# Convolving in PSUM, another order of normalising and gating, and matmuls that nobody reads

### What is the reference?

```python
h = layer_norm(x, ln_in_g, ln_in_b)
z = h @ w_in + b_in
q, k, v, xl, gl = split(z)            # 512 columns each
y_attn = chunk_band_attention(q, k, v, rel_table)
xl = causal_dwconv(xl, lconv_w, lconv_b)      # 4 taps along the tokens
r = sigmoid(blocks(xl) @ w_a + b_a); i = sigmoid(blocks(xl) @ w_x + b_x)
a = exp(-8 * r * softplus(-lam)); u = sqrt(1 - a * a) * (i * xl)
hs[t] = a[t] * hs[t - 1] + u[t]               # a scan over all tokens
y = concat(y_attn, hs * gelu(gl)) @ w_out + b_out
h = layer_norm(ALPHA * h + y, ...)
h = layer_norm(ALPHA * h + conv_gated_ffn(h), ...)
```

### What does the change do?

- The convolution's running sum stays in PSUM: ACT's second step writes the bank of the product in place, DVE's first two taps write it there, and the third writes `xc`. ACT no longer waits for a free `xc`; DVE waits for it ahead of the third tap. PE's `xl_product(s)` waits until unit s - 2 is convolved, in place of evacuated.
- The first product of `gated(s)` is written in place in the gate's bank, and the second takes it from there; the wait for `u_done` stands between them. PE's gates wait for the second product.
- Order: DVE convolves unit 0 ahead of its loop; POOL makes `xc_lo` of units 0 and 1 ahead of the norms of that turn; ACT evacuates units 1, 2 and 3 ahead of normalising (unit 3 after normalising tile 8 and its gates), and where a turn has two gate units it normalises between them. Two of the four last steps of the rates' series move to an earlier place on DVE.
- The low part of job 3 goes from DVE to POOL, ahead of the norm of tile 2. The identity for the transposes is loaded ahead of job 0.
- Matmuls on a tile of zeros (`warm`), whose results are overwritten: 18 at the start of PE, 2, 8 and 4 in the first product, 12 ahead of the third.

The hunks that name the new semaphore are left out, and lines without a change but for one on either side.

```diff
@@ -82,7 +82,7 @@
 
-POOL_JOBS = {JOB_V[1], JOB_V[3], JOB_OUT + 5, JOB_OUT + 7}
+POOL_JOBS = {3, JOB_V[1], JOB_V[3], JOB_OUT + 5, JOB_OUT + 7}
 
@@ -217,6 +217,7 @@
     z = m.at(R_Z, "z", [7, ZP])
+    warm = m.at(R_RING, "warm", [512], F32R)
     raw = m.at(R_RAW, "raw", [RAW_SLOTS, D])
@@ -501,8 +502,8 @@
                 load_x(t)
+            sp.dma_start(ident[:, :], io["ident"]).then_inc(ident_in, 16)
             load_job(0)
-            sp.dma_start(ident[:, :], io["ident"]).then_inc(ident_in, 16)
             load_job(1)
@@ -563,6 +564,7 @@
             g = nc.gpsimd
+            g.memset(f32(warm[:, :]), 0.0).then_inc(warm_set, 1)
             g.memset(minus_half[:, :], -0.5).then_inc(pool_const, 1)
@@ -640,6 +642,8 @@
             done_norm = N0 + len(TILE_OF_BLOCK[1])
+            for j in sorted(POOL_JOBS)[:1]:
+                weights_lo(j)
             norm_of(N0)
@@ -649,13 +653,16 @@
                 xl_head(s)
+                if s < 2:
+                    xc_low(s)
                 for _ in norm_tiles(s):
...
                     input_u(i)
-                xc_low(s)
+                if not (s < 2):
+                    xc_low(s)
                 for i in now[1:]:
@@ -815,10 +822,7 @@
 
-                if s >= 3:
-                    act.wait_ge(xc_lo_done, s - 2)
-                    act.wait_ge(gate_in, s - 2)
-                nc.scalar.activation(xc[s % 3][:, 0:n], bank(2 + s % 2)[:, 0:n], ACT.Identity,
+                nc.scalar.activation(bank(2 + s % 2)[:, 0:n], bank(2 + s % 2)[:, 0:n], ACT.Identity,
                                      scale=col("taps", NA * (CW - 1) + c), bias=conv0[:, late, c:c + 1]
@@ -876,12 +880,23 @@
                     h_high(b, k)
-                for i in gate_units(s):
+                if s == 3:
+                    for _ in norm_tiles(s - 1):
+                        normalise(done_norm)
+                        done_norm += 1
+                for n, i in enumerate(gate_units(s)):
+                    if n:
+                        for _ in norm_tiles(s - 1):
+                            normalise(done_norm)
+                            done_norm += 1
                     gates(i)
-                for _ in norm_tiles(s - 1) if s else ():
+                if s in (1, 2, 3):
+                    xl_evacuate(s)
+                for _ in norm_tiles(s - 1) if s and s != 3 and len(gate_units(s)) < 2 else ():
                     normalise(done_norm)
                     done_norm += 1
-                xl_evacuate(s)
+                if s == 0 or s >= NA:
+                    xl_evacuate(s)
                 if s == 0:
@@ -1070,17 +1085,18 @@
                 n = BLOCKS[b][1]
-                dst = xc[s % 3][:, 0:n]
+                sums, dst = bank(2 + s % 2)[:, 0:n], xc[s % 3][:, 0:n]
+                tap = lambda k, to: v.scalar_tensor_tensor(to, xl[:, s % 2, k:k + n], col("taps", NA * k + c), sums,
+                                                           ALU.mult, ALU.add)
                 dve.wait_ge(xc_in, s + 1)
                 dve.wait_ge(xl_ready, s + 1)
-                for k in range(CW - 1):
-                    if k:
-                        own.wait()
-                    step = v.scalar_tensor_tensor(dst, xl[:, s % 2, k:k + n], col("taps", NA * k + c), dst,
-                                                  ALU.mult, ALU.add)
-                    if k < CW - 2:
-                        own.did(step)
-                step.then_inc(conv_done, 1)
+                for k in range(CW - 2):
+                    own.did(tap(k, sums))
+                    own.wait()
+                if s >= 3:
+                    dve.wait_ge(xc_lo_done, s - 2)
+                    dve.wait_ge(gate_in, s - 2)
+                tap(CW - 2, dst).then_inc(conv_done, 1)
                 dve.wait_ge(conv_done, s + 1)
@@ -1091,13 +1107,12 @@
                 dve.wait_ge(gate_act_done, s + 1)
+                i = bank(6 + s % 2)[:, 0:n]
+                v.scalar_tensor_tensor(i, i, 1.0, xc[s % 3][:, 0:n], ALU.add, ALU.mult).then_inc(gate_in, 1)
+                dve.wait_ge(gate_in, s + 1)
                 if b > 0:
                     dve.wait_ge(u_done, NA * (b - 1) + c + 1)
-                own_inflow = inflow[:, c, 0:n]
-                v.scalar_tensor_tensor(own_inflow, bank(6 + s % 2)[:, 0:n], 1.0, xc[s % 3][:, 0:n],
-                                       ALU.add, ALU.mult).then_inc(gate_in, 1)
-                dve.wait_ge(gate_in, s + 1)
-                v.scalar_tensor_tensor(own_inflow, decay[:, c, 0:n], 1.0, own_inflow, ALU.add, ALU.mult
+                v.scalar_tensor_tensor(inflow[:, c, 0:n], decay[:, c, 0:n], 1.0, i, ALU.add, ALU.mult
                                        ).then_inc(recur_ready, 1)
@@ -1149,7 +1164,7 @@
                 a, a2, acc = soft[:, 2, :], soft[:, 3, :], rate[:, 0, :]
-                for d in (9, 7, 5, 3):
+                for d in (5, 3):
                     chain(v.scalar_tensor_tensor(acc, acc, 1.0 / d, a2, ALU.add, ALU.mult))
@@ -1171,12 +1186,15 @@
                 stats_of(n)
+            for d in (9, 7):
+                chain(v.scalar_tensor_tensor(rate[:, 0, :], rate[:, 0, :], 1.0 / d, soft[:, 3, :], ALU.add, ALU.mult))
             z1 = z_slot(NORM_ORDER[1])
...
             for j in range(4):
-                weights_lo(j)
+                if j not in POOL_JOBS:
+                    weights_lo(j)
                 h_partial(0, 2 * j)
@@ -1185,6 +1203,7 @@
             weights_lo(JOB_GATES)
+            convolve(0)
             for s in range(UNITS):
@@ -1197,7 +1216,8 @@
                     gated(i)
-                convolve(s)
+                if s:
+                    convolve(s)
                 if s in FRONT_JOBS:
@@ -1428,6 +1448,13 @@
         def _(pe):
+            def keep_busy(to, n):
+
+                for _ in range(n):
+                    nc.tensor.matmul(bank(to)[:, :], warm[:, 0:P], warm[:, :], start=True, stop=True)
+
+            pe.wait_ge(warm_set, 1)
+            keep_busy(3, 18)
             pe.wait_ge(ident_in, 16)
@@ -1446,13 +1473,16 @@
                 if s >= 2:
-                    pe.wait_ge(xc_in, s - 1)
+                    if s == 2:
+                        keep_busy(7, 12)
+                    pe.wait_ge(conv_done, s - 1)
                 if s == 0:
...
                     if s == 0 and k % 2 == 0:
+                        keep_busy(3, (0, 2, 8, 4)[k // 2])
                         wait_low(pe, JOB_XL + k // 2)
@@ -1466,7 +1496,7 @@
                 if s >= 2:
-                    pe.wait_ge(gate_in, s - 1)
+                    pe.wait_ge(recur_ready, s - 1)
                 for kind in range(2):
@@ -1501,7 +1531,7 @@
                 elif gr < 4:
-                    pe.wait_ge(xc_in, UNITS)
+                    pe.wait_ge(conv_done, UNITS)
                 elif GROUPS[gr - 4][0] == "g":
```

More of the change, by code:

```diff
@@ L354, in program @@
     (pool_const, soft_act, rates_ready, proj_done, proj_hi, proj_lo, mask_done, q_halo_done, res_row, carried, y_lru_done,
-     valid_done, near_ready, near_split, xc_in, recip_done, down_half, centred, scaled, y0_ready) = map(sem, (
+     valid_done, near_ready, near_split, xc_in, recip_done, down_half, centred, scaled, y0_ready, warm_set) = map(sem, (
         "pool_const", "soft_act", "rates_ready", "proj_done", "proj_hi", "proj_lo", "mask_done", "q_halo_done", "res_row",
-        "carried", "y_lru_done", "valid_done", "near_ready", "near_split", "xc_in", "recip_done", "down_half", "centred", "scaled", "y0_ready"))
+        "carried", "y_lru_done", "valid_done", "near_ready", "near_split", "xc_in", "recip_done", "down_half", "centred", "scaled", "y0_ready", "warm_set"))
     (scored, max_done, exp_done, normed, probs_turned, split_hi, split_lo, halo_copied, attended, out_hi,
```

### What does the profiler show before the change?

One profiled execution on the slowest core, in us unless ns is written; L12 is line 12 of the kernel. 1 busy time (PEld: TensorE's weight loads), 2 busy tenths in 40 slices (PEclk: granted clock), 3 DMA queues, 4 the chain that ended last, 5 costly groups with the idle time before them and its releaser, 6 DMA issues.

```text
span 582.9 us, 8635 instructions; the slowest of 8 cores (576.1 to 582.9 us)
## 1 busy us (share of the span) xinstructions
PE 527.8 (91%) x3183; PEld 478.7 (82%) x3183; DVE 434.3 (75%) x689; ACT 321.4 (55%) x494; POOL 207.7 (36%) x314
## 2 busy tenths in 40 slices
PE   1766999896999999999999999979999999999994
PEld 1755997695878889888889988779999999999993
DVE  5976899997878679741377644669889878888866
ACT  3767888987384766401476640146555565555520
POOL 1332647957453610720364330012122322332212
PEclk9767999898899999999999979979999999999998
DMA  7813071000001525140022063065565656655501
GB/s 221 254 74 109 2 227 63 2 0 1 1 1 42 162 97 182 54 145 1 10 72 73 2 219 106 1 224 182 193 205 199 200 182 180 200 191 167 166 1 73
DMA packets 18656, 65.30 MB, mean 112 GB/s; under 512 B 2211, under 2 KB 2739, under 8 KB 18614
## 3 DMA queue, kind: packets, MB, share of 16 engines
q1 hardware_dynamic: 18614, 64.75, 34.3%
HBM read 63.69 MB, written 1.05 MB: 111 GB/s over the span
## 4 chain that ended last, share of the span: by engine, by line
PE 66%; DVE 12%; POOL 6%; ACT 6%; issue 5%; DMA 3%; SPq 0%; DVEq 0%; POOLq 0%; ACTq 0%
PE pair L195 19%; PE pair L196 18%; PE pair L197 18%; PE pair L1620 5%; DMA z<-in_x 3%; DVE xc L1079 3%; PE pair L1563 2%; POOL state L636 2%; POOL xc_lo L627 2%; PE pair L1573 2%; ACT z L857 1%; POOL hT_lo L599 1%; DVE h_part L1066 1%; DVE stats L1030 1%; PE pair L1554 1%
## 5 line engine op out<-in xcount | busy, mean ns | idle before, releaser
L195 PE MATMUL pair<-h1T_hi,ffn_hi 128*128 128x258 f32 x352 | 100.7, 286 | 0.5 <-DVE h1T_lo L1326 0.5
L196 PE MATMUL pair<-h1T_lo,ffn_hi 128*128 128x258 f32 x352 | 100.3, 285 | 0.0
L197 PE MATMUL pair<-h1T_hi,ffn_lo 128*128 128x258 f32 x352 | 100.2, 285 | 0.0
L788 ACT ACTIVATE ffn_hi<-raw 128x1024 fp32r<-128x1024 f32 x66 | 69.8, 1060 | 53.1 <-PE pair L197 32.5
L761 POOL TENSOR_SCALAR up<-up,cols 128x2 f32<-128x2 f32 x44 | 45.8, 1042 | 137.7 <-ACT up L994 137.5
L1023 DVE TENSOR_TENSOR ffn_lo<-raw,ffn_hi 128x1024 fp32r<-128x1024 f32 x66 | 81.0, 1229 | 12.9 <-ACT ffn_hi L788 12.8
L195 PEld LDWEIGHTS pair<-h1T_hi,ffn_hi 128*128 128x128 f32 x352 | 67.4, 191 | 1.4 <-DVE h1T_lo L1326 0.6
L196 PEld LDWEIGHTS pair<-h1T_lo,ffn_hi 128*128 128x128 f32 x352 | 67.6, 192 | 0.8
L197 PEld LDWEIGHTS pair<-h1T_hi,ffn_lo 128*128 128x128 f32 x352 | 67.3, 191 | 0.0
L195 PE MATMUL pair<-hT_hi,wxl_hi 128*128 128x384 f32 (+2 forms) x160 | 58.6, 366 | 3.1 <-DVE hT_lo L1060 3.1
L196 PE MATMUL pair<-hT_lo,wxl_hi 128*128 128x384 f32 (+2 forms) x160 | 57.5, 360 | 0.0
(11 more groups left out here) (219 smaller groups left out, 1363.3 us busy)
## 6 DMA issues: line engine op xcount, KB each, us to landing
raw<-in_weights SPq DMA_DIRECT2D x95, 512.0 KB, 4.5
z<-in_x SPq DMA_DIRECT2D x16, 512.0 KB, 8.1
gain<-in_ln_g SPq DMA_DIRECT2D x2, 512.0 KB, 6.2
shift<-in_ln_b SPq DMA_DIRECT2D x2, 512.0 KB, 6.9
gain<-in_ln_in_g SPq DMA_DIRECT2D x1, 512.0 KB, 10.9
shift<-in_ln_in_b SPq DMA_DIRECT2D x1, 512.0 KB, 11.6
b_out<-in_b_out SPq DMA_DIRECT2D x1, 512.0 KB, 5.4
near_a<-in_near SPq DMA_DIRECT2D x1, 512.0 KB, 5.1
```

Of the source, the lines that this page charges most:

```text
L195: pe.matmul(out, w_hi, x_hi, start=start, stop=False)
L196: pe.matmul(out, w_hi, x_lo, start=False, stop=False)
L197: return pe.matmul(out, w_lo, x_hi, start=False, stop=stop)
L788: nc.scalar.activation(hi, raw[:, j % RAW_SLOTS, :], ACT.Copy, scale=weight_scale(j)).then_inc(w_hi_done, 1)
```

### How fast was the old version?

| | us |
|---|---|
| median of 3 runs (lowest to highest) | 583.56 (581.55 to 583.71) |
| the profiled execution | 584.72 |
| its span, first to last instruction, slowest core (core 1) | 582.9 |
| spans of all cores | 576.1 to 582.9 |
| busy: PE, DVE, ACT, POOL | 527.8, 434.3, 321.4, 207.7 |

### Faster or slower?

New time over old: 0.9884, so faster.

| | before | after |
|---|---|---|
| median (lowest to highest), us | 583.35 (581.55 to 583.71) | 576.14 (575.77 to 577.03) |
| the profiled execution | 584.72 | 577.03 |
| its span, slowest core | 582.9 (core 1) | 575.2 (core 7) |
| spans of the other cores | 576.1 to 580.0 | 568.8 to 571.8 |

The ratio is 0.9884, with a 95% interval of 0.9863 to 0.9904: faster by 7.2 us, where 8.7 was forecast. 576.14 lies inside the range, 1.2 above the forecast.

What follows compares the result with a forecast made beforehand. Bound: chained short steps to 60 us, DVE's pace from 84 to 121, PE dense from 177. 4.7 + 1.3 + 2.0 + 0.7 + 0.8 - 0.8 = 8.7 us gained, giving 574.9 us; range 569.5 to 580.5.

Steps and rivals of the forecast that it cites:

- A: The front, up to DVE's partials at 64.00 us: queue order on DVE, POOL and ACT brings them 4.7 us earlier.
- B: 60 to 84 us: DVE's waits for POOL's `xl_head` (1.0) and slowed taps (0.3) go, 1.3 us gained.
- C: 84 to 121 us, DVE sets the pace: PSUM operands make taps 0.76 us and end slowing beside POOL, 2.0 us gained.
- D: Wait until 144.68 us: unit 14's slowed convolution quickens, less about 0.7 for the gates' later release; 0.7 us gained.
- E: PE's 0.93 us wait until 175.14 us stands behind another slowed convolution; 0.8 us gained.
- dummies: 44 added matmuls, mostly hidden; the 12 ahead of the third product cost the front at half clock: -0.8 us.
- wait of 144.68: PE's 4.7 us wait for a gated product of unit 12, forecast to remain but come 10 us earlier.
- the likeliest rival: The dummies cost the front most of its gain at half clock: gain 4.5 us, time 579; chance 0.17.
- the rule that the prediction set aside: Throttled clock is the default, activity releases it; so the first 18 dummies would save nearly 2 us of PE time.
- rival 2: PE becomes the bound if DVE keeps up in 84 to 121 us: gain 12.7 us, time 570.8; chance 0.10.
- rival 4: Waits only move on to tile 8, with 1 to 2 us left of the gain: time 582; chance 0.07.
- rival 3: Dependent taps in PSUM are slower, 33 on DVE's path from unit 4 to 14: time 587; chance 0.06.

Runs made afterwards that it cites:

- n0: The changed kernel with all 44 dummy matmuls left out; 574.26 us, ratio 0.9861 to the kernel before.
- s2: The changed kernel without dummies, with the convolution's running sum and first gated product back in SBUF; 580.25 us, ratio 0.9954 to the kernel before.
- p: The kernel before with only the convolution's sum and first gated product in PSUM, old order, no dummies; 580.16 us, ratio 0.9955.
- r: p with ACT normalising between the gates where a turn has two gate units; 579.38 us, ratio 0.9949 to the kernel before.

### Why was the prediction right, and where it was not?

The sign and the size came out, with the terms off in both directions; that they nearly cancel is luck. By the landmarks' medians:

| step | forecast | measured |
|---|---|---|
| A, the front, to unit 4 | 4.7 | 3.3 |
| B, to unit 7 | 1.3 | 0.8 |
| C, to unit 11 | 2.0 | 1.8 |
| D, to unit 15 | 0.7 | 1.3 |
| E, to unit 19 | 0.8 | 1.2 |
| dummies | -0.8 | 0 at every landmark (n0) |

A, B and C were 2.1 too large together, D and E 1.0 too small, and the dummies' 0.8 was not lost. The landmarks' gain of 8.4 is then close to the 8.7; the time's 7.2 is less, as the slowest core stood 3.7 us above the middle one after and 2.4 before (means over the timed runs), and no term stood for that.

**A was too large.** By the medians over the cores block 2's first transposes came at 47.3 in place of 51.2, 3.9 us earlier, where 5.5 was forecast from core 1. The term that let half of ACT's 4.4 us of waits for transposes go, 2.3 in the sum, was mis-sized: on core 1 they went to 3.4, on core 7 to 3.3. The gates of unit 0 were put at about 33, while the term for the dummies had the third product, which stands ahead of them, end at 35.2 at half clock. On the middle core that product ended at 34.4 and the gates began at 34.3, later than before (33.5); on two cores it ended behind 35.5, the prediction's own mark for a wrong front (36.27 on core 7). And the term was read off core 1, whose cast of unit 4 ended at 64.1 where the middle core's ended at 62.6. The cause was right in the main: ACT evacuates unit 1 at 30.2 on the middle core in place of 34.3, near the 29.7 forecast plus its two small steps, and the order alone (s2) brings 2.7 at unit 4, PSUM alone loses 1.4.

**B** set 1.0 for DVE's waits for `xl_head`. Between the casts of units 4 and 7 they fell on the middle core from 0.65 us to 0.15, over the whole front from 8 waits to 5.

**C was right, by its mechanism too.** The taps and second products, core 7, against 818 and 927:

```profile
L1089 DVE SCALAR_TENSOR_TENSOR pair<-xl,cols,pair 128x512 f32<-128x512 f32 x16 | 12.0, 751 | 5.2 <-ACT pair L825 4.7 <-POOL conv_tail L622 0.2
...
L1089 DVE SCALAR_TENSOR_TENSOR xc<-xl,cols,pair 128x512 f32<-128x512 f32 x8 | 6.0, 748 | 0.3
...
L1115 DVE SCALAR_TENSOR_TENSOR inflow<-decay,pair 128x512 f32<-128x512 f32 x8 | 5.5, 688 | 0.3
```

0.75 against the 0.76 taken from the row that reads PSUM, none slowed, and the second product 0.24 off. From unit 7 to unit 11 PSUM alone brings the whole 1.8 (p 32.9, before 34.7), the order alone nothing (s2 34.7). That tile 15's wait ends earlier without any gain "beyond C" holds for PE's next wait (1.14 on the partials), but not as a rule: with DVE quick, r shows that it is worth over 2 us further on.

**D and E were too small,** since they counted single steps, 1.05 and 0.4, and took the parts as if they added. The experiments showed that from unit 11 to 19 the order alone loses 1.3 us on before (64.7 against 63.4), PSUM alone gains 0.3, and both together gain 2.3 (61.1). The later wait for `recur_ready`, set at 0.7, is in this sum and was not measured by itself. The wait of 144.68 came back as 4.25 at 138.46, 6.2 us earlier, not 10.

**The dummies** were the likeliest rival. The front loses nothing by them, and the 1.8 us between the runs with the 12 and without is in the slowest core alone. The reading of the earlier trace rows at 12 us was wrong: the transposes with no PE work before them did not run at full clock, and the rule that the prediction set aside holds for them. With 18 dummies ahead some cores did them in 1.74 us in place of 2.79. That the 18 buy nothing in time came out all the same, since PE waits for DVE behind them; it was right for another reason than the one given. That PE becomes the bound (rival 2) did not happen: DVE is busy 35.37 of 37 us. That nothing moves (rival 4) is out by the landmarks. Taps in PSUM (rival 3) were the gain, not the loss: the copying rule of the Trainium skill (VectorE: DVE Perf Modes, "Rules for kernel authors"), to copy PSUM to SBUF ahead of many operations, loses here: a tap took 0.82 on average, the slowing beside POOL included (0.77 alone), against 0.75.

### What carries over to other kernels?

Where VectorE and GpSimd work side by side, count the SBUF inputs of each VectorE instruction: moving one of two into PSUM took 1.05 us off three taps that were slowed, and nothing was lost where they were not (0.75 against 0.77 at 512 columns). When two engines take turns as the last, forecast an order and a speed-up together, since each alone ran into the wait that the other removes (2.7 and 2.6 us alone, 8.1 together). Try matmuls that nobody reads by leaving them out: here the kernel without any was at least as quick, 574.3 against 576.1. And when one core decides the time, compare the middle cores too, or a late loss of one core passes for the price of the change.

### What was not expected of the hardware?

A listed granted clock of 1.00 need not be a full clock: twelve transposes of a core that had done nothing took 2.79 us under it, as at 0.50, where 1.74 is the time at 1.00. The durations of like matmuls tell which it was. And in 6 of the 14 profiled runs one or two of the eight cores lost over 2 us late, with the kernel before and without dummies too, each time with the granted clock at 0.50 near 330 us, where the other cores had 1.00.
